# ScalarE's SiLUs of convolved and of projected rows a slot later, and a regrouped end, in a one-core hybrid decoder layer

### What is the reference?

```python
proj = rmsnorm(x, g_mix) @ w_in                    # q|k|v, z, two logits per head, GLU halves
qkv = silu(causal_depthwise_conv(qkv_in, w_short))  # width 4: the "projected rows", spilled to DRAM
o, s_new = gated_delta_rule(l2norm(q), l2norm(k), v, g, beta, s0)
o = rmsnorm(o, g_o) * silu(z)
glu = a * sigmoid(b)
cv = causal_depthwise_conv(glu, w_dw) + b_dw        # width 31: the "convolved rows"
cv = silu(group_layernorm(cv) * g_cln + b_cln)
x = x + concat([o, cv]) @ w_out
x = x + square(relu(rmsnorm(x, g_mlp) @ w_up)) @ w_down
x = x + (p_emb @ w_ple) * sigmoid(rmsnorm(x, g_ple) @ w_ple_gate)
y = rmsnorm(x, g_final)
```

### Which lines change?

Four placements in the schedule move by one slot (half a job), and the end is rebuilt.

- The convolved rows' SiLU gets a stage of its own, `co`, a slot after the norm's scaling `cs` on VectorE; before, ScalarE ran it as its part of `cs`.
- In the second sequence, for blocks j >= 2, the SiLU of the projected rows and its store are a slot later. One operand split (`op`, fourth block of sequence 0) is a slot later.
- At the end, seven of the eight column blocks of tiles NT-4, NT-3 and NT-2 are turned before the final norm is known, into PSUM banks that differ per tile (`LAST`); the eighth follows when it is ready. ScalarE scales tiles NT-4, NT-2 and NT, VectorE NT-3 and NT-1, in halves of 512 columns, into a buffer for each tile. The stores have no buffer to wait for.
- VectorE adds a square of the `ple` rows after the next piece's `take`; the table for logarithm and exponential is loaded after the last sigmoid; the final norm's sums wait for their own piece.

```diff
@@ schedule: norms
         for what in ("cm", "cq", "cv", "cr", "cs"):
             put(h, what, s, p)
             h = adv(h)
+        put(h, "co", s, p)
@@ schedule
         for j in range(QT):
-            put(half("qkv", s, j) + 4, "si", s, j)
-            put(half("qkv", s, j) + 5, "spq", s, j)
+            late = 1 if s and j >= 2 else 0
+            put(half("qkv", s, j) + 4 + late, "si", s, j)
+            put(half("qkv", s, j) + 5 + late, "spq", s, j)
...
-        put([o0 - 8, o0 - 7, o0 - 6, o0 - 3][k] if k < CT else ...
+        put([o0 - 8, o0 - 7, o0 - 6, o0 - 2][k] if k < CT else ...
...
     end = 2 * len(JOBS)
+    put(end, "ye")
     put(end + 1, "yr", 1)
-    for n, i in enumerate(TILES[1]):
-        put(end + 2 + n, "y", i)
+    put(end + 2, "ys")
@@ sync: stores
+            def store_last():
+                for n, i in enumerate(TILES[1]):
+                    sp.wait_ge((ye_act, ye_dve)[n % 2], n // 2 + 1)
+                    sp.dma_start(rows_of(o["y_p"][0], o["y_s"], i), last_rows_of(i)).then_inc(st_y[PES.index(i) % 2], 16)
@@ scalar
+                if job.s and job.i == KT - 1 and c:
+                    table("natural_log_exp_and_others")
...
+            def last_rows():
+                act.wait_ge(yr_done, 2)
+                for i in (NT - 4, NT - 2, NT):
+                    n, (a, b) = tokens_of(i)[0], LAST[i]
+                    act.wait_ge(y_tr, PES.index(i) + 1)
+                    for bank, cols in ((a, slice(0, D // 2)), (b, slice(D // 2, D))):
+                        last = nc.scalar.activation(last_rows_of(i)[0:n, cols], ps[0:n, bank, :], ACT.Copy, scale=rtok[0:n, i:i + 1])
+                    last.then_inc(ye_act, 1)
...
-                      "sp": sample, "cq": norm_square, "cr": norm_root, "cs": norm_out, "op": operand, "hq": qkv_history,
+                      "sp": sample, "cq": norm_square, "cr": norm_root, "co": norm_out, "op": operand, "hq": qkv_history,
@@ tensor
             def last_norm(s):
-                pe.wait_ge(acc_n, acc_count(s, 2, KT - 1, len(PIECES[s]) - 1))
+                pe.wait_ge(acc_n, acc_count(s, 2, KT - 1, 0))
                 pe.wait_ge(b6, SIX[("yr", s)])
                 for i in TILES[s]:
                     c0, n = local(i)
+                    if s and c0 >= PIECES[s][0][1]:
+                        pe.wait_ge(acc_n, acc_count(s, 2, KT - 1, 1))
...
+            def early_turns():
+                gate = at_job("gate", 1, KT - 1)
+                pe.wait_ge(x_g, unit_count(1, KT - 2, 1))
+                pe.wait_ge(y_cp, HT)
+                pe.wait_ge(b6, SIX[("st", 1, 1)] + 2)
+                for m in range(KT - 1):
+                    turn(NT - 4, m)
+                gone(pe, gate, 0)
+                gone(pe, gate, 1)
+                for m in range(KT - 1):
+                    turn(NT - 3, m)
+                gone(pe, at_job("ple", 1, KT - 1), 0)
+                for m in range(KT - 1):
+                    turn(NT - 2, m)
+
+            def late_turns():
+                pe.wait_ge(x_g, unit_count(1, KT - 1, 1))
+                for i in (NT - 4, NT - 3, NT - 2):
+                    turn(i, KT - 1).then_inc(y_tr, 1)
+                gone(pe, at_job("ple", 1, KT - 1), 1)
+                pe.wait_ge(b6, SIX[("yr", 1)] + 1)
+                for m in range(KT):
+                    last = turn(NT - 1, m)
+                last.then_inc(y_tr, 1)
+                pe.wait_ge(ye_act, 1)
+                for m in range(KT):
+                    last = turn(NT, m)
+                last.then_inc(y_tr, 1)
@@ vector
+            def last_rows():
+                dve.wait_ge(yr_done, 2)
+                for i in (NT - 3, NT - 1):
+                    dve.wait_ge(y_tr, PES.index(i) + 1)
+                    a, b = LAST[i]
+                    nc.vector.tensor_scalar(last_rows_of(i)[:, 0:D // 2], ps[:, a, :], rtok[:, i:i + 1], None, ALU.mult)
+                    nc.vector.tensor_scalar(last_rows_of(i)[:, D // 2:], ps[:, b, :], rtok[:, i:i + 1], None, ALU.mult).then_inc(ye_dve, 1)
...
                 for job, c in EVICT[h - 1] if h else []:
-                    if job.kind in finish:
+                    if job.kind in finish and job.kind != "ple":
                         finish[job.kind](job, c)
                 for job, c in EVICT[h]:
                     if job.kind in take:
                         take[job.kind](job, c)
+                for job, c in EVICT[h - 1] if h else []:
+                    if job.kind == "ple":
+                        finish_ple(job, c)
```

More of the change, by code:

```diff
@@ L327, in schedule @@
     for k in range(KT):
-        put([o0 - 8, o0 - 7, o0 - 6, o0 - 3][k] if k < CT else max(scan_end + 1, o0 - 2 + (k - CT) // 2), "op", 0, ORDER[k])
+        put([o0 - 8, o0 - 7, o0 - 6, o0 - 2][k] if k < CT else max(scan_end + 1, o0 - 2 + (k - CT) // 2), "op", 0, ORDER[k])
     for k in range(KT):
@@ L548, in build @@
         yrow = [at(MX, f"yrow{n}", [P, D], off=21504 + 4096 * n) for n in range(2)]
+        yall = at(M0, "yall", [P, HT, D], off=51200)
+        ysam = at(M0, "ysam", [NS, D], off=0)
         of = at(OR, "of", [P, KT, TS[1]])
@@ L651, in build @@
             sem(n) for n in ("sample_mm", "sample_dve", "sample_act", "sample_v_masked", "sample_decayed", "sample_ds", "sample_updated"))
+        yr_done, ye_act, ye_dve = sem("y_root"), sem("y_rows_by_act"), sem("y_rows_by_dve")
         op_hi, op_lo, h_hi, h_lo, sq_out, sq_done, acc_n = (
@@ L741, in op_rows, with last_bank, last_rows_of @@
             return op0_conv_lo[:, k - PR, :] if s == 0 and x and k >= PR else op[s][x][:, k, :]
+        LAST = {NT - 4: (4, 5), NT - 3: (7, 0), NT - 2: (1, 2), NT - 1: (3, 6), NT: (4, 5)}
+        def last_bank(i, m):
+            return LAST[i][m // 4]
+        def last_rows_of(i):
+            return yall[:, i - HT, :] if i < NT else ysam[:, :]
         def xs_of(i):
@@ L905, in store_y @@
                 sp.dma_start(rows_of(o["y_p"][0], o["y_s"], i), yrow[e % 2][0:tokens_of(i)[0], :]).then_inc(st_y[e % 2], 16)
-            spills_first = {"spq": spill_qkv, "spz": spill_z}
-            stages = {"qt": load_qt, "zt": load_zt, "pr": store_pairs, "bl": store_rates, "lp": load_pairs,
+            def store_last():
+                for n, i in enumerate(TILES[1]):
+                    sp.wait_ge((ye_act, ye_dve)[n % 2], n // 2 + 1)
+                    sp.dma_start(rows_of(o["y_p"][0], o["y_s"], i), last_rows_of(i)).then_inc(st_y[PES.index(i) % 2], 16)
+            stages = {"ys": store_last, "qt": load_qt, "zt": load_zt, "pr": store_pairs, "bl": store_rates, "lp": load_pairs,
                       "tt": store_inverses, "tl": load_inverses, "xr": load_rows, "s0": load_states, "ss": store_state,
                       "hq": store_qkv_history, "hg": store_glu_history, "pl": load_p, "y": store_y}
+            spills_first = {"spq": spill_qkv, "spz": spill_z}
             def load_vectors():
@@ L1355, in last_norm @@
                 cols = slice(lo, lo + len(TILES[s]))
-                ac.step(nc.scalar.activation(rtok[:, cols], ltok[:, cols], ACT.Exp, scale=-0.5))
+                nc.scalar.activation(rtok[:, cols], ltok[:, cols], ACT.Exp, scale=-0.5).then_inc(yr_done, 1)
+                act.wait_ge(yr_done, s + 1)
             def y_rows(i):
@@ L1363, in y_rows @@
                                      ACT.Copy, scale=rtok[0:n, i:i + 1]).then_inc(y_cp, 1)
-            stages = {"xq": lambda: row_sums(TILES[1]), "x": rows_hi, "gs": softplus, "ge": gate_exps, "si": silu, "tok": squares,
+            def last_rows():
[6 more added lines that the diff above has]
+                    last.then_inc(ye_act, 1)
+            stages = {"ys": last_rows, "xq": lambda: row_sums(TILES[1]), "x": rows_hi, "gs": softplus, "ge": gate_exps, "si": silu, "tok": squares,
                       "dk": decays, "nr": norms, "bk": back, "bl": turned_rates, "uw": inverse_times, "gsq": gate_square, "gno": gate_rms,
-                      "sp": sample, "cq": norm_square, "cr": norm_root, "cs": norm_out, "op": operand, "hq": qkv_history,
+                      "sp": sample, "cq": norm_square, "cr": norm_root, "co": norm_out, "op": operand, "hq": qkv_history,
                       "hg": glu_history, "st": stats, "pe": p_rows, "yr": last_norm, "y": y_rows}
@@ L1765, in y_rows, with turn @@
                 last.then_inc(y_tr, 1)
-            stages = {"vec": vectors, "his": histories, "x": rows_in, "abt": logits, "ge": gate_sums, "dk": decays, "tok": tokens,
+            def turn(i, m):
+                c0, n = local(i)
+                return nc.tensor.transpose(ps[0:n, last_bank(i, m), m % 4 * P:(m % 4 + 1) * P], xT[1][:, m, c0:c0 + n], ident[:, :])
+            def early_turns():
[25 more added lines that the diff above has]
+                last.then_inc(y_tr, 1)
+            stages = {"ye": early_turns, "ys": late_turns, "vec": vectors, "his": histories, "x": rows_in, "abt": logits, "ge": gate_sums, "dk": decays, "tok": tokens,
```

(4 more changed lines are left out.)

### What does the profiler show before the change?

How to read it: one execution, slowest core, us unless ns; L and a number is a source line. 1 busy time by engine, 2 the same in 40 slices (tenths; PEclk the granted TensorE clock), 3 DMA queues, 4 the chain that set the end, 5 groups by cost and what they waited for, 6 DMA issues and landing times.

```text
span 1487.1 us, 27977 instructions
## 1 busy us (share of the span) xinstructions
PE 1424.4 (96%) x11722; PEld 1251.6 (84%) x11722; DVE 985.8 (66%) x1713; ACT 629.3 (42%) x1031; POOL 68.8 (5%) x84
## 2 busy tenths in 40 slices
PE   5999989899999999999999998999999999999997
PEld 4887778788887877777777776899999999999997
DVE  5867999898766788879967656655434434344553
ACT  5655425545454232352223345555413224134455
POOL 0000100000000050110001000000000000000000
PEclk9999999999999999999999999999999999999999
DMA  7445534332235325523323323433333333233232
GB/s 235 120 136 147 130 118 137 92 99 88 58 93 112 94 60 150 138 74 91 114 79 83 83 63 103 140 114 114 86 86 87 98 86 86 86 90 99 87 85 87
DMA packets 282514, 153.46 MB, mean 103 GB/s; under 512 B 37428, under 2 KB 273132, under 8 KB 282381
## 3 DMA queue, kind: packets, MB, share of 16 engines
q1 hardware_dynamic: 282245, 151.15, 36.0%
q10 hardware_dynamic: 144, 0.52, 0.1%
HBM read 135.06 MB, written 17.00 MB: 102 GB/s over the span
## 4 chain that ended last, share of the span: by engine, by line
PE 74%; DVE 17%; issue 3%; DMA 2%; ACT 2%; SPq 1%; DVEq 0%; ACTq 0%
PE ps L1443 67%; DVE of L2162 5%; DVE w_lo L1795 2%; DVE yb L1878 2%; DVE Xp L2077 1%; PE ps L1588 1%; DVE prod L2076 1%; PE ps L1616 1%; PE ps L1530 1%; DMA w_raw<-in_w_up 1%; DMA xin<-in_x_prompt 1%; DVE Vn L2089 0%; DVE xT L1833 0%; PE ps L1628 0%; PE ps L1710 0%
## 5 line engine op out<-in xcount | busy, mean ns | idle before, releaser
L1045 ACT ACTIVATE w_hi<-w_raw 128x1024 fp32r<-128x1024 f32 (+3 forms) x258 | 232.1, 901 | 237.4 <-DMA w_raw<-in_w_down 129.2
L1795 DVE TENSOR_TENSOR w_lo<-w_raw,w_hi 128x1024 fp32r<-128x1024 f32 (+3 forms) x258 | 267.1, 1035 | 55.0 <-ACT w_hi L1045 54.5
L1443 PE MATMUL ps<-hh_hi,w_hi 128*128 128x256 f32 (+1 forms) x960 | 176.4, 326 | 3.3 <-ACT hh_hi L1135 1.9
L1443 PE MATMUL ps<-hh_lo,w_hi 128*128 128x256 f32 (+1 forms) x960 | 179.0, 326 | 0.0
L2162 DVE SCALAR_TENSOR_TENSOR of<-gl,wdw,of 128x512 f32<-128x512 f32 x240 | 177.5, 778 | 1.0
L1443 PE MATMUL ps<-hh_hi,w_lo 128*128 128x256 f32 (+1 forms) x960 | 173.8, 323 | 0.0
L1833 DVE TENSOR_TENSOR xT<-xT,ps 128x512 f32<-128x512 f32 (+2 forms) x152 | 84.0, 552 | 124.9 <-PE ps L1443 124.5
L1443 PEld LDWEIGHTS ps<-hh_hi,w_hi 128*128 128x128 f32 x960 | 144.2, 188 | 19.4 <-issue 2.7
L1443 PEld LDWEIGHTS ps<-hh_lo,w_hi 128*128 128x128 f32 x960 | 144.4, 188 | 15.2 <-issue 2.4
L1443 PE MATMUL ps<-u_hi,w_hi 128*128 128x512 f32 (+2 forms) x768 | 149.2, 329 | 8.2 <-DVE xT L1833 4.8
L1443 PEld LDWEIGHTS ps<-hh_hi,w_lo 128*128 128x128 f32 x960 | 144.9, 188 | 14.1 <-issue 1.0
(11 more groups left out here) (270 smaller groups left out, 1716.3 us busy)
## 6 DMA issues: line engine op xcount, KB each, us to landing
w_raw<-in_w_up SPq DMA_DIRECT2D x64, 512.0 KB, 4.2
w_raw<-in_w_in SPq DMA_DIRECT2D x48, 512.0 KB, 3.9
w_raw<-in_w_down SPq DMA_DIRECT2D x64, 256.0 KB, 2.8
w_raw<-in_w_down SPq DMA_DIRECT2D x32, 512.0 KB, 3.7
w_raw<-in_w_out SPq DMA_DIRECT2D x16, 512.0 KB, 3.7
w_raw<-in_w_ple_gate SPq DMA_DIRECT2D x16, 512.0 KB, 3.9
qt<-qkv_dram SPq DMA_DIRECT2D x8, 768.0 KB, 6.0
xin<-in_x_prompt SPq DMA_DIRECT2D x8, 512.0 KB, 6.6
```

The costliest lines, as they stand in the source:

```text
L1045: nc.scalar.activation(w_hi[job.slot][:, 0:job.kts, 0:job.m], w_raw[job.slot][:, 0:job.kts, 0:job.m], ACT.Copy).then_inc(w_hid, 1)
L1443: last = nc.tensor.matmul(dst, weights[w][:, k, 0:m], rows[:, lo:hi], start=n == 0, stop=n == size - 1)
L1795: nc.vector.tensor_tensor(w_lo[job.slot][:, 0:job.kts, 0:job.m], w_raw[job.slot][:, 0:job.kts, 0:job.m], w_hi[job.slot][:, 0:job.kts, 0:jo ...
```

### How fast was the old version?

| what | value |
|---|---|
| time, median of 3 runs | 1491.5 us (1489.12 to 1491.54) |
| the profiled execution, its time / its span | 1488.93 us / 1487.1 us |
| granted TensorE clock, mean | 0.993 |
| busy share: TensorE matmul, weight load | 96%, 84% |
| busy share: VectorE, ScalarE, GpSimd | 66%, 42%, 5% |
| chain that ended last: TensorE, VectorE, issue, DMA, ScalarE | 74%, 17%, 3%, 2%, 2% |
| matmul busy in 40 slices of 37 us | 5 in the first, 7 in the last, 9 (one 8) between |
| last projection's matmul ends | about 1470.0 us |

### Faster or slower?

Faster: a run takes 0.68% less time than it did.

| | before | after |
|---|---|---|
| time, median (lowest to highest), runs | 1491.52 us (1489.12 to 1493.75), 4 | 1482.28 us (1479.13 to 1484.03), 4 |
| the profiled execution, its time / its span | 1488.93 / 1487.1 us | 1481.01 / 1479.2 us |
| last projection's matmul ends (trace) | 1470.0 us | 1466.5 us |
| from there to the end of the span | 17.1 us | 12.7 us |
| granted TensorE clock, mean | 0.993 | 0.995 |

The change made the kernel faster: ratio 0.9932, 95% interval 0.9916 to 0.9949, that is 10.1 us of 1491.52 (7.6 to 12.5). Single executions of one kernel spread over several microseconds, so the difference of the two profiled executions, 7.9 us, is a sample of that gain and not its size.

A forecast was written before the change was run, and what follows sets the result against it. TensorE was taken to set the pace while the second sequence is projected, and a serial chain to bound the end: 1491.5 - 3 - 3.5 = 1485.0 us, range 1480.5 to 1489.0.

The forecast's parts named there:

- the middle: Second sequence's projection, paced by TensorE: waits of 3.2 us (late eviction) and 7.4 us (low weights); 3 us together expected back.
- the end: Serial chain of final sums, turns and five ScalarE scalings after the last projection: end near 1483.6 us, 3.5 us less.
- one late eviction: Second sequence's projection: eviction queued behind a convolved row's SiLU cost TensorE 3.2 us, expected back with the SiLU a slot later.
- The low weights: Second sequence's projection: TensorE lost 7.4 us to late low weights; little expected back, since VectorE keeps all its work.
- The turns: At the end, 21 turns at 0.19 us each run from 1470.0 to 1474.0, where TensorE had waited.
- queueing of the stores: At the end, four 512 KB stores leave within about 1.5 us of each other; queueing should add 1 to 2 us.
- the last three scalings: Old end, on ScalarE: of five scalings of 1.11 us, the last three each wait about 1 us for a row buffer's store.
- The strongest way to the other side: Later SiLUs behind GLU's first sigmoids: two more table loads, 1.3 us each, evictions held, stores queue fully; about 1492 us; slower 0.05.

### Why was the prediction right, and where its sizes were off?

The forecast was 1485.0 us (1480.5 to 1489.0), from 3 us in the middle and 3.5 us at the end; the measured median is 1482.28, inside the range. The direction and both places were right. The two gains are separate: with the convolved rows' SiLU (and the operand split that reads it) moved alone the kernel took 1486.15 us beside 1491.65 (5.4 us less by the recorded ratio, as all gains here, interval 3.6 to 7.3), with the new end alone 1487.62 (3.3 us less, 1.5 to 5.1). **The main cause of the measured 10.1 us is the convolved rows' SiLU leaving ScalarE's way, and after it the new end**; the two add up to 8.7 us, within the interval of the whole.

**The middle, mis-sized: 3 us forecast, 5.4 us measured.** The mechanism was the one forecast: ScalarE stood 3.15 us in front of that SiLU until VectorE had scaled the row, and a PSUM bank that TensorE needed was read only afterwards. The forecast counted one late eviction, 3.2 us. Two things were left out of its sum, and a third took part of the gain back. First, the same thing happens again 116 us later, at the last sigmoids of the GLU, outside the stretch in which TensorE's waits had been summed. There the kernel before has, on ScalarE:

```profile
397.93 1.28 ACT L1040 ACT_TABLE_LOAD   x1
400.25 0.82 ACT L1310 ACTIVATE of<-of,vec 128x512 f32<-128x512 f32 x1 [1.04 <-DVE of L2198]
401.09 1.28 ACT L1040 ACT_TABLE_LOAD   x1
402.38 0.38 ACT L1085 ACTIVATE yb<-ps 128x256 f32<-128x256 f32 x1
```

Two table loads, a wait and the SiLU stand before the sigmoid that empties the bank, and TensorE waited 3.5 us. After the change the first sigmoid goes first, although the stretch has one table load more, and 1.7 us of waiting are left:

```profile
395.23 1.28 ACT L1059 ACT_TABLE_LOAD   x1
396.52 0.38 ACT L1104 ACTIVATE yb<-ps 128x256 f32<-128x256 f32 x1
396.93 1.28 ACT L1059 ACT_TABLE_LOAD   x1
398.22 0.82 ACT L1331 ACTIVATE of<-of,vec 128x512 f32<-128x512 f32 x1
398.94 1.05 ACT L1064 ACTIVATE w_hi<-w_raw 128x1024 fp32r<-128x1024 f32 x1
400.01 1.28 ACT L1059 ACT_TABLE_LOAD   x1
401.31 0.41 ACT L1104 ACTIVATE yb<-ps 128x288 f32<-128x288 f32 x1
```

Second, a wait of TensorE cost more than its length, because the engine came back at half its clock. TensorE's timeline before, and the same matmuls after:

```profile
286.90 2.26 PE L1443 MATMUL ps<-hm_hi,w_hi 128*128 128x288 f32 x8 [3.24 <-ACT yb L1074]
288.95 1.68 PE L1443 MATMUL ps<-hm_lo,w_hi 128*128 128x288 f32 x8
```

```profile
284.08 1.33 PE L1474 MATMUL ps<-hm_hi,w_hi 128*128 128x288 f32 x8
285.25 1.22 PE L1474 MATMUL ps<-hm_lo,w_hi 128*128 128x288 f32 x8
```

That is 0.9 + 0.5 = 1.4 us on top of the 3.24; the granted clock from 288 to 290 us was 0.51 before and 1.00 after, that is the lower and the upper of its two levels, 1.2 and 2.4 GHz. The Trainium skill, TensorE: Matmul & The Clock Gate, Part 1, names the same two levels and says that idleness brings the lower one; the trace agrees. The second wait carried 1.4 us of the same kind. This price is not fixed: in the trace of the kernel with the new end alone, the same 3.5 us wait was followed by matmuls at a clock of 1.00 that lost nothing, while after the 3.2 us wait the clock stayed at 0.50 until 292 us.

Third, a wait on VectorE came up where there had been none. With the eviction early, TensorE reaches the delta rule's next state sooner, at 293.2 us, and waits 1.36 us for it; before, it came to the same matmuls at 295.9 without a wait.

```profile
293.21 0.24 PE L1619 MATMUL ps<-S,WT 64*32 64x64 f32 x1 [1.36 <-DVE S L2162]
```

In these two traces the terms are 3.24 + 1.4 at the first place, 1.8 + 1.4 at the second, and 1.36 back: 6.5 us, near the 6.1 us that the next rows give.

**What was given back.** By the rows of VectorE's low weights, which come in the same order in both traces, the profiled execution after was 0.5 us behind at 275 us and 5.6 us ahead at 413 us, 6.1 us won, but only 3.6 us ahead at 559 us. In between lies the sample rows' state update with its many small matmuls, where the clock fell in both traces; in the kernel after (a line has the window, five engines' busy times, the granted clock, the DMA share and GB/s):

```profile
514.00:516.00 2.00, 2.00 (x47) 1.98 (x43) 0.00 (x0) 0.00 (x0) 0.00 (x0) 0.58 0.52 149
516.00:518.00 2.00, 2.00 (x7) 1.61 (x6) 0.56 (x1) 1.92 (x3) 1.88 (x2) 0.50 0.01 3
518.00:520.00 2.00, 2.00 (x7) 1.52 (x6) 1.28 (x1) 0.35 (x1) 2.00 (x2) 0.50 0.00 0
```

It stayed low longer there than before (0.51 and 0.63 in two windows of 2 us). The same matmuls lost 1.7 us by it (128 small ones took 4.63 instead of 3.90 us, the eight behind them 3.78 instead of 2.79). The change is not needed for that: kernels that differ only at the end have this drop at different lengths. With all scaling left to ScalarE the windows from 514 us read 0.70, 0.50 and 0.94, where the kernel after has 0.58, 0.50, 0.50 and 0.72; and the kernel before with nothing but its own row buffers at the end has 0.50 for three windows, from 520 to 526 us, where the kernel before has 0.51 and 0.63. So a single trace is a poor measure of the middle. Over all traces, the last projection's matmul ended at 1470.0, 1471.7, 1472.2 and 1472.4 us with the SiLU in its old place, and at 1466.4, 1466.4, 1466.5 and 1469.1 with it moved, which fits the 5.4 us of the timed runs better than the 3.5 us between the profiled executions before and after.

**The low weights: right.** Of TensorE's 7.4 us for them little was forecast to come back; 7.5 us stayed.

**The end: the sum near, by luck; its terms not.** Forecast were 13.6 us from the last projection to the end, measured 12.7, because two errors offset each other. The turns had been priced at 0.19 us each from a row of the old end; they took 2.45/21 = 0.12. That row had run at half clock, after the engine's 3 us wait; the granted clock from 1475 to 1477 us was 0.50. Later in the same trace, at a clock of 1.00, eight turns took 1.06 us, 0.13 each, so the better price stood there already:

```profile
1478.91 1.06 PE L1764 MATMUL ps<-c_ident,xT 128*128 128x128 f32 x8 [0.27 <-ACT yrow L1362]
```

In the new end the early turns fill the wait and the clock stayed at 1.00. So scaling starts 4.0 us after the last projection, not the 6.1 us that were forecast. Against that, queueing of the stores was forecast at 1 to 2 us and is 2.8: the stores run at about 400 GB/s from the first on, and the last scaling's early finish is worth nothing. This is shown by leaving all scaling to ScalarE: the last scaling ended 2.1 us later and the end took the same 12.7 us. Two slips in the forecast's working decided nothing: of the last three scalings one waited 0.55 us for a store, not about 1 us, and three scalings of 1.1 us from 1476.1 end at 1479.4, not 1479.8.

The 4.4 us by which the end is shorter are two parts: the first scaling starts 4.0 instead of 6.0 us after the last projection, and from it to the end of the span there are 8.8 instead of 11.1 us. Buffers of their own in the old order, tried alone, brought most of the second part (9.4 us) and nothing of the first (6.9 us), so that the end took 16.2 us. What brings the first part was not tried alone; by the rows it is the early turns together with the earlier sums.

**The strongest way to the other side came in its conditions and not in its price.** It was that the later SiLUs fall among the GLU's first sigmoids, cost two more table loads and hold evictions up, while the stores queue. The queueing came, 2.8 us, and the end is shorter all the same. The loads came too: from 338 to 352 us the kernel after loads a table four times (338.8, 341.1, 347.0 and 348.7), the kernel before twice (342.7 and 350.0). But from 300 to 385 us TensorE waited for no eviction in either trace. With the projected rows' SiLUs moved alone the kernel took 1489.08 us beside 1491.65 (1.6 us less, interval 0 to 3.3), and the whole change without them 1480.27 us, no slower than with them. Of the change's title, that half does nothing measurable.

### What carries over to other kernels?

When an engine that executes in order both empties PSUM banks and waits for another engine's result, put the waiting operation behind the evictions of its slot, even if a table load is added; and look for the same pattern over the whole trace before summing its waits. Price a wait of TensorE with the half-clock matmuls that can stand behind it (0 to 1.4 us here after the same 3.5 us wait), ask which wait comes next once one is gone, and do not carry a duration from a row that ran at half clock to a place where the engine stays busy. At an end that stores its results, get the first store out early: once the stores run without a gap, faster producers add nothing.

### What did the runs show of the hardware?

- TensorE's clock: in the trace before, around and after the waits of 3.2 and 3.5 us, the granted clock was 0.50 to 0.65 in the windows from 286 to 290 and from 402 to 406 us, and the matmuls behind lost 1.4 us each time. It is not so after every wait: it stayed at 1.00 after 3.5 us near 403 with the new end alone and after 2.7 us near 222 in the kernel after, where it fell to 0.50 after 2.0 us near 206. Drops also came without a wait, in the stretch of small matmuls of the sample update, and their place and length differ from trace to trace.
- Stores of 512 KB: alone one landed 2.6 us after its issue; five queued ones (the last of 128 KB) moved 387 to 420 GB/s together, in whole slices of 0.6 us behind the first, and the last landed 4.1 us after its issue instead of 1.9. The Trainium skill, DMA: Bandwidth & Descriptors, Specifications, gives 435 GB/s as the fabric's ceiling; these rows lie just under it. Which limit held them no run shows.
- In the kernel after, issuing the fourth and fifth of these stores took SyncE's queue 1.18 and 1.21 us instead of 0.34. With one scaling engine, where stores were issued 1.1 to 1.2 us apart, each took 0.33 to 0.36 us, though the transfers ran without a gap there too.
